# Halving the token range at the borders of sub-layers in a two-layer decoder trunk, and a last projection with 512 weight columns moving

## The chip, the cores and the metric

The kernel runs on one core of a Trainium2 chip. Its time is that of the device for one execution, in microseconds (us). Before the change three executions took 1195.2, 1195.86 and 1196.71 us, with a median of 1195.86 us.

## The reference

A trunk of two decoder layers for 256 tokens of 1024 features, with 16 learned meta tokens put ahead, so 272 tokens run through it. Each layer has three sub-layers: a feed-forward network, a token mixer, a second feed-forward network. Around each stands an RMS norm on either side:

```
h += 1/2 * post_norm(SwiGLU_1(pre_norm(h)))      # 1024 -> 2816 -> 1024
h +=       post_norm(Mixer(pre_norm(h)))
h += 1/2 * post_norm(SwiGLU_2(pre_norm(h)))
```

```
rms_norm(x, g) = x * rsqrt(mean(x*x) + 1e-6) * g        # over the 1024 features of a token
swiglu(x)      = (silu(x @ w_gate) * (x @ w_up)) @ w_down
```

The mixer of layer 0 ("ab") has retention heads and gated-delta heads, that of layer 1 ("cd") has window attention and stick-breaking heads. Each has one input projection (4104 or 2304 columns) and one output projection of 1024 by 1024. The meta tokens are dropped at the end. All is float32.

## The kernel before, in words

**Layout.** Activations are held transposed: features on the 128 partitions, tokens along the free dimension (`hT`, `yT`, `u_hi`, `u_lo` have 8 feature blocks of 272 tokens). A projection takes a block of 128 by 128 weights as the stationary operand and moves the tokens past it, so one matmul has 272 moving columns (256 in the last two sub-layers' ends, where the meta tokens are no longer needed).

**Precision.** Each float32 operand is split into two float32r parts. A product takes three matmuls: high weights with high input, high weights with low input, low weights with high input (`tile`, lines 1531 to 1533). Each of them loads its own 128 by 128 stationary block.

**Weights.** They are streamed in chunks of 1024 rows by 256 columns (a down projection has 22 row blocks, in `THIRDS` of 8, 7 and 7). SyncE's queue loads them into a ring of `NR` = 6 slots (`load`). ScalarE writes the high part into a ring of `NW` = 4 slots (`hi`, line 631). VectorE writes the low part over the loaded chunk (`lo`, line 1018). TensorE counts used chunks in `s_used`, which frees both rings. So the queues of ScalarE and VectorE hold chunk work (1.9 and 2.3 us a chunk) in a fixed order between the work on activations.

**A seam**, as this document calls the border between two sub-layers, goes as follows. The last projection has four blocks of 256 output columns, each with all tokens. After each block ScalarE squares it (`y_sq`) and copies it with its gain (`yT`), and VectorE adds the squares (`ss`). After the last block TensorE sums over the partitions with a matrix of ones (`post_norm_sum`, lines 1586 and 1588), ScalarE makes the inverse root (`inverse_root`, lines 669 and 670), VectorE scales `yT` and adds it to `hT` (`update_h`, lines 1066 and 1067), ScalarE makes `u_hi` (line 685), VectorE `u_lo` (line 1073). The next sub-layer's first chunks then take the feature blocks as they come (`first_tiles`, lines 1565, 1568 and 1569): two chunks at a time before "ffn" and "ab", one before "cd". The pre-norm's own root is not waited for: it is applied to the outputs later, and its sum of squares runs after the first chunks.

There are five seams: after ffn (k = 0), ab (1), ffn (2), ffn (3) and cd (4). The sixth sub-layer (k = 5, an ffn) ends the kernel: its post-norm runs as at a seam, then 16 transposes bring the result into token order (line 2080), ScalarE and VectorE copy it out of PSUM, and four stores follow.

**What sets the order.** Each engine has one instruction stream written out by hand, and semaphores that count tie them together. Nothing is planned at run time.

Of the kernel before, what the change touches and what calls it, by code (L numbers as in the profile page):

```python
# [28 lines left out]
P = 128  # L29
# [16 lines left out]
NDOWN = NBLK * NT  # L46
BANK = 512
# [26 lines left out]
AB_BANK = (0, 2, 4, 0, 2, 0, 2, 0, 2, 0, 2, 0, 2, 0, 0, 0)  # L74
# [18 lines left out]
CD_ORDER = [3, 5, 4, 6, 2, 0, 1, 7, 8]  # L93

# [49 lines left out]
def build(nc, a, c, out):  # L144
# [18 lines left out]
    with ctx:  # L163
# [34 lines left out]
        o_tok = at("o_tok", [P, 2, D], F32, arena)  # L198
        cw_tok = at("cw_tok", [4 * 12, P], F32, arena + 3 * D * 4 + P * 4)
        assert arena + 2 * KF * T * 4 <= nc.sbuf_usable_end  # L200
# [96 lines left out]
        s_ytile = sem("last_output_tile_but_one")  # L297
        s_ysq0 = sem("first_tile_squared")
# [12 lines left out]
        s_oT = sem("output_transposed")  # L311
        s_oa = sem("first_output_tile_copied")
        s_oc = sem("second_output_tile_copied")
# [155 lines left out]
        def rows(n):  # L469

            for kind, b, _, _ in subs:
                if b <= n < b + SIZES[kind]:
                    if kind == "ffn" and n - b >= 2 * NPAIR:
# [13 lines left out]
        def sum_bank(kind):  # L487

            return {"ffn": 3, "ab": 6, "cd": 7}[kind]
# [5 lines left out]
        def out_tokens(k):  # L495

            return slice(N_META if k >= len(subs) - 2 else 0, T)

# [20 lines left out]
        def _(sp):  # L519
# [7 lines left out]
            def load(n, src):  # L527
# [3 lines left out]
                dst = raw[:, n % NR, 0:rows(n) * CB].rearrange("p (k c) -> p k c", c=CB)  # L531
                sp.dma_start(dst, src).then_inc(s_raw[n % NR], 16)

            for k, (kind, b, layer, f) in enumerate(subs):
                if kind == "ffn":
# [17 lines left out]
                    load(b + 2 * NPAIR - 1, wu[:, :, FF - CB:FF])  # L553
                    for blk in range(NBLK):
# [34 lines left out]
            for g in range(2):  # L589
                cols = slice(g * BANK, (g + 1) * BANK)  # L590
                for t, copied in enumerate((s_oa, s_oc)):
                    sp.wait_ge(copied, g + 1)
                    sp.dma_start(out[0, t * P:(t + 1) * P, cols], o_tok[:, t, cols]).then_inc(s_out, 16)
# [27 lines left out]
        def _(act):  # L621
# [25 lines left out]
            def y_block(k, i, n):  # L647


                q, layer, blk = NBLK * k + i, subs[k][2], block_at(subs[k][0], i)  # L650
                if q >= 2:
                    act.wait_ge(s_ss, q - 1)
                last, tok = i == NBLK - 1, out_tokens(k)
                if last:
                    act.wait_ge(s_ytile, k + 1)
# [1444 lines left out]
```

## Time and profile before

| | |
|---|---|
| median of three runs | 1195.86 us |
| the profiled execution's own time | 1195.76 us |
| its span (first to last instruction) | 1193.8 us |
| TensorE matmul / weight load busy | 95% / 93% |
| VectorE / ScalarE busy | 60% / 46% |
| HBM read | 176 MB, 149 GB/s over the span |

The table is read so: TensorE does something almost all of the time, and the others have room on average. A matmul's record is longer than the distance between the starts of two matmuls, because they are pipelined. What a matmul costs in a dense stretch is that distance, called pitch here.

### The profile page before, as it was taken

To read this page: it belongs to the slowest core of one execution; us is meant where nothing else is said; L and a number is where in the kernel's file an instruction comes from. 1 tells how busy PE (TensorE), PEld (TensorE's weight loads), DVE (VectorE), ACT (ScalarE), POOL (GpSimd) and SP (SyncE) were. 2 spreads that over 40 slices of the span, in tenths; PEclk is the share of its full clock that TensorE was granted. 3 is DMA by queue.
4 is the path that set the end of the run, shared out by engine and by line. 5 is a ranking of instruction groups with operands and counts; after the bars stand their busy time and mean duration, and the time that the engine had idled before them with its cause. 6 is when DMAs were issued, how large, how long until landed. Compare 5 with 4: busy or idle time off the path is not lost.

```text
span 1193.8 us, 20098 instructions
## 1 busy us (share of the span) xinstructions
PE 1138.9 (95%) x8979; PEld 1113.5 (93%) x8979; DVE 714.5 (60%) x753; ACT 547.3 (46%) x623; POOL 8.7 (1%) x12
## 2 busy tenths in 40 slices
PE   5999999899999899999999999999899699999997
PEld 5999999789999789999998999999899498999996
DVE  5565644668784676656446656554757636756542
ACT  5534343456633565343434544344463545444441
POOL 0000000000000000000000000000001100000000
PEclk9999999899999999999999999999999789999998
DMA  8656557677432145555563655455264024555530
GB/s 253 189 170 195 168 173 164 129 154 139 91 107 71 36 142 181 174 177 167 167 195 106 212 177 177 164 164 176 90 218 130 1 88 156 181 178 189 177 128 36
DMA packets 175780, 178.70 MB, mean 150 GB/s; under 512 B 4912, under 2 KB 174400, under 8 KB 175696
## 3 DMA queue, kind: packets, MB, share of 16 engines
q1 hardware_dynamic: 175696, 177.44, 49.8%
q8 instruction: 70, 1.15, 0.4%
q14 instruction: 14, 0.11, 0.0%
HBM read 176.38 MB, written 1.05 MB: 149 GB/s over the span
## 4 chain that ended last, share of the span: by engine, by line
PE 90%; DVE 5%; ACT 2%; DMA 2%; issue 1%; SPq 0%; DVEq 0%; ACTq 0%
PE ps L1531 24%; PE ps L1533 24%; PE ps L1532 24%; PE ps L1601 8%; PE ps L1568 2%; PE ps L1596 2%; PE ps L1569 2%; PE ps L1565 2%; DMA raw<-ab_w_in 1%; DVE w_lo L1018 1%; DVE hT L1067 1%; DVE yT L1066 1%; ACT w_hi L631 0%; DMA g_tok<-norm_gains 0%; PE ps L1588 0%
## 5 line engine op out<-in xcount | busy, mean ns | idle before, releaser
L1531 PE MATMUL ps<-u_hi,w_hi 128*128 128x272 f32 (+1 forms) x1696 | 491.3, 290 | 0.0
L1533 PE MATMUL ps<-u_hi,w_lo 128*128 128x272 f32 (+1 forms) x1696 | 487.9, 288 | 0.0
L1532 PE MATMUL ps<-u_lo,w_hi 128*128 128x272 f32 (+1 forms) x1696 | 486.0, 287 | 0.0
L1018 DVE TENSOR_TENSOR w_lo<-raw,w_hi 128x2048 fp32r<-128x2048 f32 (+1 forms) x169 | 378.0, 2259 | 123.3 <-ACT w_hi L631 123.3
L631 ACT ACTIVATE w_hi<-raw 128x2048 fp32r<-128x2048 f32 (+1 forms) x169 | 314.8, 1870 | 178.3 <-PE ps L1533 164.5
L1531 PEld LDWEIGHTS ps<-u_hi,w_hi 128*128 128x128 f32 x1696 | 319.5, 188 | 1.8 <-issue 0.8
L1532 PEld LDWEIGHTS ps<-u_lo,w_hi 128*128 128x128 f32 x1696 | 319.4, 188 | 0.3
L1533 PEld LDWEIGHTS ps<-u_hi,w_lo 128*128 128x128 f32 x1696 | 319.4, 188 | 0.0
L1531 PE MATMUL ps<-hid_hi,w_hi 128*128 128x272 f32 (+1 forms) x704 | 201.5, 286 | 0.0
L1533 PE MATMUL ps<-hid_hi,w_lo 128*128 128x272 f32 (+1 forms) x704 | 201.2, 286 | 0.0
L1532 PE MATMUL ps<-hid_lo,w_hi 128*128 128x272 f32 (+1 forms) x704 | 200.9, 285 | 0.0
L1532 PEld LDWEIGHTS ps<-hid_lo,w_hi 128*128 128x128 f32 x704 | 132.7, 188 | 0.0
L1531 PEld LDWEIGHTS ps<-hid_hi,w_hi 128*128 128x128 f32 x704 | 132.4, 188 | 0.0
L1533 PEld LDWEIGHTS ps<-hid_hi,w_lo 128*128 128x128 f32 x704 | 132.3, 188 | 0.0
L1036 DVE TENSOR_TENSOR prod<-gates,ps 128x544 f32<-128x544 f32 (+1 forms) x44 | 31.4, 713 | 164.5 <-PE ps L1533 158.7
L638 ACT ACTIVATE gates<-gates 128x544 f32<-128x544 f32 (+1 forms) x44 | 28.7, 653 | 158.2 <-DVE gates L1026 158.2
L1568 PE MATMUL ps<-u_hi,w_hi 128*128 128x272 f32 (+1 forms) x176 | 53.3, 328 | 18.3 <-ACT u_hi L685 13.4
L1568 PEld LDWEIGHTS ps<-u_hi,w_hi 128*128 128x128 f32 x176 | 39.5, 224 | 21.4 <-issue 20.0
L1569 PE MATMUL ps<-u_hi,w_lo 128*128 128x272 f32 (+1 forms) x176 | 51.9, 320 | 0.0
L1026 DVE TENSOR_TENSOR gates<-ps,rstd 128x544 f32<-128x544 f32 (+1 forms) x44 | 31.4, 713 | 28.4 <-ACT rstd L670 23.4
L1569 PEld LDWEIGHTS ps<-u_hi,w_lo 128*128 128x128 f32 x176 | 39.5, 224 | 0.0
L644 ACT ACTIVATE hid_hi<-prod 128x544 fp32r<-128x544 f32 (+1 forms) x44 | 28.0, 636 | 24.2 <-DVE prod L1037 24.2
(291 smaller groups left out, 939.6 us busy)
## 6 DMA issues: line engine op xcount, KB each, us to landing
raw<-ffn_w_gate SPq DMA_DIRECT2D x44, 1024.0 KB, 5.4
raw<-ffn_w_up SPq DMA_DIRECT2D x44, 1024.0 KB, 5.3
raw<-ffn_w_down SPq DMA_DIRECT2D x32, 896.0 KB, 4.6
raw<-ffn_w_down SPq DMA_DIRECT2D x16, 1024.0 KB, 5.0
raw<-ab_w_in SPq DMA_DIRECT2D x16, 1024.0 KB, 13.7
raw<-cd_w_in SPq DMA_DIRECT2D x9, 1024.0 KB, 5.4
raw<-ab_w_out SPq DMA_DIRECT2D x4, 1024.0 KB, 5.1
raw<-cd_w_out SPq DMA_DIRECT2D x4, 1024.0 KB, 5.1
```

The costliest lines, as they stand in the source:

```text
L631: act.activation(w_hi[:, n % NW, 0:rows(n) * CB], raw[:, n % NR, 0:rows(n) * CB], ACT.Copy)\
L638: act.activation(g, g, ACT.Silu).then_inc(s_silu, 1)
L644: act.activation(hid_hi[:, slice(2 * j, 2 * j + 2), tok], prod[:, j % 2, :, tok], ACT.Copy)\
L1018: dve.tensor_tensor(dst, src, w_hi[:, n % NW, 0:rows(n) * CB].bitcast(F32), ALU.subtract)\
L1026: dve.tensor_tensor(gates[:, j % 2, :, tok], two(pair_banks(j), tok), rstd_two(1, tok), ALU.mult)\
L1036: step.done(dve.tensor_tensor(to, gates[:, j % 2, :, tok], two(pair_banks(j) + 2, tok), ALU.mult))
L1531: pe.matmul(o, wh, rhs_hi[:, kk, tok], start=first and kk == 0, stop=False)
L1532: pe.matmul(o, wh, rhs_lo[:, kk, tok], start=False, stop=False)
L1533: ins = pe.matmul(o, wl, rhs_hi[:, kk, tok], start=False, stop=last and kk == rows(n) - 1)
L1568: pe.matmul(o, wh, u_hi[:, kk, tok], start=kk == 0, stop=False, skip_group_check=True)
L1569: pe.matmul(o, wl, u_hi[:, kk, tok], start=False, stop=False, skip_group_check=True)
L1601: return pe.matmul(o, lhsT, rhs, start=start, stop=stop, skip_group_check=True)
```

## The change

At each of the five seams the tokens are cut into two halves of 136 (128 after "cd").

- The last output blocks go half by half. After a mixer these are the last two blocks (`last_blocks`), after an ffn the last block with its three thirds (`last_down_block`). Half 0 is finished first; then half 1 is computed while half 0 goes through its norm.
- The post-norm's sum, root, update and the making of `u_hi` and `u_lo` are done for each half. A sum has three matmuls in place of two.
- The first two chunks of the next sub-layer run over half 0 with all eight feature blocks, then over half 1. "cd" now starts with two chunks too. Banks of PSUM are given out anew for this.
- ScalarE and VectorE get a hand-written order for the seam (`seam`).
- The down projection of the last ffn is turned round (`last_down`): 128 tokens of the hidden activations are stationary and 512 weight columns move, so its result is in token order. Its chunks have 4 or 3 row blocks by 512 columns. The 16 transposes of `hT` move to its start, the gain comes as a broadcast row (`g_row`), the squares are summed by ScalarE's accumulator, and the last step is one multiply-add for each 512 columns.

The core of the diff:

```diff
+LAST_ROWS = ((0, 4), (4, 8), (8, 12), (12, 16), (16, 19), (19, 22))
...
+        def half_tokens(k, x):
+            tok = out_tokens(k)
+            n = (tok.stop - tok.start) // 2
+            return slice(tok.start + n * x, tok.start + n * (x + 1))
...
+            def seam(k):                                     # ScalarE
+                kind, n = subs[k][0], subs[k + 1][1]
+                t0, t1 = half_tokens(k, 0), half_tokens(k, 1)
+                if kind == "ffn":
+                    hi(n)
+                    hi(n + 1)
+                else:
+                    hi(n + 1)
+                    y_half(k, 2, 0, n - 2)
+                y_half(k, 3, 0, n - 1)
+                post_norm(k, 0)
+                input_hi(k + 1, 0, 0, 2, t0)
+                if kind != "ffn":
+                    y_half(k, 2, 1, n - 2)
+                hi(n + 2)
+                input_hi(k + 1, 0, 2, 4, t0)
+                y_half(k, 3, 1, n - 1)
+                input_hi(k + 1, 0, 4, 6, t0)
+                post_norm(k, 1)
+                input_hi(k + 1, 0, 6, 8, t0)
+                inputs_and_squares(k + 1, 1, t1)
+                pre_norm(k + 1)
...
-            def first_tiles(k, n, bank, count):
+            def first_tiles(k, n, bank):
...
+                for x in range(2 if k else 1):
+                    tok = half_tokens(k - 1, x) if k else tokens(k)
+                    for g in range(KD // 2 + 1):
...
+                                        pe.matmul(o, wh, u_hi[:, kk, tok], start=kk == 0, stop=False,
+                                                  skip_group_check=True)
...
+                        if k and x == 0 and g == 0:
+                            post_norm_sum(k - 1, 1)
...
+            def last_blocks(k, n):
+                kind = subs[k][0]
+                (a0, b0), (a1, b1) = HALF_BANK[kind][2], HALF_BANK[kind][3]
+                half_chunk(n, a0, u_hi, u_lo, half_tokens(k, 0)).then_inc(s_yt, 1)
+                half_chunk(n + 1, a1, u_hi, u_lo, half_tokens(k, 0)).then_inc(s_yt, 1)
+                pe.wait_ge(s_yc, ysq_at[k, 1, None])
+                half_chunk(n, b0, u_hi, u_lo, half_tokens(k, 1), between=lambda: post_norm_sum(k, 0)).then_inc(s_used, 1)
+                half_chunk(n + 1, b1, u_hi, u_lo, half_tokens(k, 1)).then_inc(s_used, 1)
...
+                third(0, 0, a_)
+                third(1, 0, a_)
+                pe.wait_ge(s_yc, ysq_at[k, 1, None])
+                third(0, 1, b_).then_inc(s_used, 1)
+                third(2, 0, a_).then_inc(s_yt, 1)
+                third(1, 1, b_, between=lambda: post_norm_sum(k, 0)).then_inc(s_used, 1)
+                third(2, 1, b_).then_inc(s_used, 1)
...
+            def last_down(f, b):                             # TensorE
+                for z in range(2):
+                    for i, (k0, k1) in enumerate(LAST_ROWS):
...
+                        for t in range(2):
+                            o, tok = ps[:, 2 * z + t, :], slice(N_META + t * P, N_META + (t + 1) * P)
+                            for kk in range(k0, k1):
...
+                                pe.matmul(o, hid_hi[:, kk, tok], wh, start=kk == 0, stop=False, skip_group_check=True)
+                                pe.matmul(o, hid_hi[:, kk, tok], wl, start=False, stop=False, skip_group_check=True)
+                                ins = pe.matmul(o, hid_lo[:, kk, tok], wh, start=False, stop=kk == KF - 1,
+                                                skip_group_check=True)
```

## Rows read from the trace of the kernel before

**Rows 1.** The page: busy time by engine, and the chain of waits by engine.

```profile
PE 1138.9 (95%) x8979; PEld 1113.5 (93%) x8979; DVE 714.5 (60%) x753; ACT 547.3 (46%) x623; POOL 8.7 (1%) x12
...
PE 90%; DVE 5%; ACT 2%; DMA 2%; issue 1%; SPq 0%; DVEq 0%; ACTq 0%
```

**Rows 2.** Timeline of the seam after "ab"; start us, us; idle and releaser in brackets.

```profile
433.12 0.73 PE L1586 MATMUL ps<-ss,ones 128*128 128x272 f32 x2
...
434.40 0.40 ACT L669 ACTIVATE lnv<-ps 128x272 f32<-128x272 f32 x1 [0.44 <-PE ps L1588]
...
436.24 0.52 ACT L685 ACTIVATE u_hi<-hT,gains 128x272 fp32r<-128x272 f32 x1 [0.98 <-DVE hT L1067]
...
436.91 0.36 PE L1568 MATMUL ps<-u_hi,w_hi 128*128 128x272 f32 x1 [2.54 <-ACT u_hi L685]
```

**Rows 3.** Chain of waits at the first seam; start us, us, what.

```profile
203.42 14.46 DMA raw<-ab_w_in
...
222.55 0.73 PE ps L1586 x2
...
226.57 0.57 PE ps L1568
```

**Rows 4.** TensorE's lines between 843 and 856 us, the seam before "cd".

```profile
L1568 PE MATMUL ps<-u_hi,w_hi 128*128 128x272 f32 x16 | 5.7, 372 | 3.2 <-ACT u_hi L685 3.2
```

**Rows 5.** Chain of waits at the seam after "cd".

```profile
987.67 0.70 PE ps L1586 x2
...
991.29 0.53 PE ps L1568
```

**Rows 6.** Windows: us, busy (instructions) of PE, PEld, DVE, ACT, POOL; granted clock, DMA.

```profile
60.00:160.00 100.00, 100.00 (x796) 100.00 (x795) 58.71 (x51) 39.61 (x33) 0.00 (x0) 1.00 0.55 175
...
1080.00:1180.00 100.00, 100.00 (x850) 100.00 (x849) 46.35 (x37) 38.31 (x36) 0.00 (x0) 1.00 0.42 137
...
223.31:230.14 6.83, 4.28 (x18) 3.60 (x17) 4.91 (x10) 2.81 (x6) 0.00 (x0) 0.50 0.77 168
438.35:441.77 3.42, 3.42 (x18) 3.42 (x17) 3.32 (x8) 1.88 (x5) 0.00 (x0) 0.50 0.00 0
```

**Rows 7.** Timeline of TensorE, stretches with 128 moving columns.

```profile
318.25 1.95 PE L1601 MATMUL ps<-XX,PP 128*128 128x128 f32 x16
320.03 0.39 PE L1601 MATMUL ps<-PP 128*128 128x128 f32 x2
```

**Rows 8.** Timeline of TensorE, matmuls with 16 moving columns.

```profile
895.80 0.37 PE L1601 MATMUL ps<-lm,masks 128*128 128x16 f32 x2
```

**Rows 9.** TensorE by form: busy us, mean ns of one, idle before.

```profile
L1601 PE MATMUL ps<-hT,w_ba 128*8 128x272 f32 x16 | 3.8, 393 | 0.0
...
L1601 PE MATMUL ps<-lm,masks 128*128 128x16 f32 x8 | 1.5, 262 | 0.0
...
L1985 PE MATMUL ps<-ident,sbv 128*128 128x128 f32 x12 | 1.5, 272 | 0.0
```

**Rows 10.** Timeline of weight loads (PEld) after a stop, at the full clock.

```profile
414.72 0.19 PEld L1596 LDWEIGHTS ps<-u_hi,w_hi 128*128 128x128 f32 x1 [1.88 <-DVE u_lo L1374]
414.83 0.19 PEld L1596 LDWEIGHTS ps<-u_lo,w_hi 128*128 128x128 f32 x1
```

**Rows 11.** The same after the first seam, at half the clock.

```profile
226.54 0.29 PEld L1568 LDWEIGHTS ps<-u_hi,w_hi 128*128 128x128 f32 x1 [3.23 <-issue]
...
226.70 0.33 PEld L1569 LDWEIGHTS ps<-u_hi,w_lo 128*128 128x128 f32 x1
```

**Rows 12.** Chain of waits at the end of the kernel.

```profile
1180.60 0.43 PE ps L1586 x2
...
1190.61 0.69 DVE o_tok L1517
```

**Rows 13.** By form: copies and products of 512 columns, and small operations.

```profile
L1003 ACT ACTIVATE o_tok<-ps 128x512 f32<-128x512 f32 x2 | 1.2, 598 | 6.5 <-PE ps L2080 6.5
...
L780 ACT ACTIVATE r<-r 128x1 f32<-128x1 f32 x1 | 0.2, 203 | 0.0
```

More of the change, by code:

```diff
@@ L998, in _ @@
                     cd(k, b)
-                post_norm(k, kind)
-            for g in range(2):
-                act.wait_ge(s_oT, 2 * g + 1)
-                act.activation(o_tok[:, 0, g * BANK:(g + 1) * BANK], ps[:, 2 + g, :], ACT.Copy).then_inc(s_oa, 1)
+                seam(k)
         @block.vector
@@ L1092, in make_input, with seam @@
                 dve.tensor_tensor(h_sq[:, 0, 0, :], h_sq[:, 0, 0, :], h_sq[:, 0, 1, :], ALU.add).then_inc(s_hadd, 1)
+            def seam(k):
+                kind, n = subs[k][0], subs[k + 1][1]
+                if kind == "ffn":
+                    lo(n)
+                    lo(n + 1)
+                else:
+                    lo(n + 1)
+                    add_squares(k, 2, 0)
+                for x in range(2):
+                    tok = half_tokens(k, x)
+                    dve.wait_ge(s_rstd, post_root(k, x))
+                    update_h(0, 1, tok)
+                    update_h(1, 2, tok)
+                    if x == 0 and kind != "ffn":
+                        add_squares(k, 2, 1)
+                    update_h(2, 4, tok)
+                    input_lo(k + 1, x, 0, tok)
+                    update_h(4, 6, tok)
+                    input_lo(k + 1, x, 1, tok)
+                    update_h(6, 8, tok)
+                    input_lo(k + 1, x, 2, tok)
+                    input_lo(k + 1, x, 3, tok)
+                lo(n + 2)
+                add_h_squares(k + 1)
+                lo(n + 3)
             def split_lo(half):
@@ L1512, in _ @@
                     cd(k, b)
-            make_input(len(subs), "none", 0)
-            for g in range(2):
-                dve.wait_ge(s_oT, 2 * g + 2)
-                dve.tensor_copy(o_tok[:, 1, g * BANK:(g + 1) * BANK], ps[:, 4 + g, :]).then_inc(s_oc, 1)
+                seam(k)
         @block.tensor
@@ L1904, in ab @@
                     ins.then_inc(s_used, 1)
-                for i in (2, 3):
-                    tiles(n + i, 2 * block_at("ab", i), u_hi, u_lo, final=i == 3)
+                last_blocks(k, n + 2)
             def cd(k, b):
@@ L2035, in cd @@
                             ins.then_inc(s_used, 1)
-                for i in (2, 3):
-                    tiles(n + i, 2 * block_at("cd", i), u_hi, u_lo, final=i == 3, tok=out_tokens(k))
+                last_blocks(k, n + 2)
             pe.wait_ge(s_const, 16)
```

442 lines of the change are left out of this document (276 added, 166 removed).

## Prediction

> **What bounds the kernel now.** I read the page first. TensorE's matmuls and its weight loads are both busy for over nine tenths of the span, and 90% of the chain of waits lies on TensorE [rows 1]: what adds TensorE time adds to the span, and what the other engines do counts only where TensorE stops for it. Next I read how the dense stretches run. A window of 100 us with 272 moving columns holds 796 matmuls, one with 256 columns holds 850 [rows 6]: a pitch of 0.1256 and 0.1177 us, at the full clock. Both are 0.46 ns a column, so at these widths the pitch goes with the columns.
>
> Then the stops. At the seam after "ab" the sums start at 433.12 and the first projection at 436.91 [rows 2], 3.79 us apart. The sums' own work is four matmul records of 0.227 each ((3.8 - 0.39) / 15, the same form with 272 columns of plain float32 [rows 9]), 0.92; 2.9 us stand still, in a chain of root, update and `u_hi`. The next seam, after the second ffn, repeats this pattern: 2.9 again. At the first seam the sums start at 222.55 and the projection at 226.57 [rows 3], 3.1 us beyond the sums. Ahead of them lies another 2.6 us, because ScalarE's queue sat behind a weight chunk that took 14.46 us to land, with the last block's squares behind it. Before "cd", TensorE waits 3.2 us for `u_hi` in three stops [rows 4], 3.5 with the sums' own gap. After "cd" the distance is 3.62 [rows 5] with 0.86 of sums, 2.8, and 0.4 ahead of the sums. Total: 5.7 + 2.9 + 2.9 + 3.5 + 3.2 = 18.2 us.
>
> A stop also costs clock. Behind each seam stands a stretch of 3.42 us (6.83 for the first) at a granted clock of 0.50, the 1.2 GHz level, and it holds 18 matmuls in 3.42 us where the full clock would do 27 [rows 6]. Half of the working part is lost: 1.8 for the first, about 1.7 for each of the others, 8.5 together. **The five seams cost 26.7 us.** The end costs more than a seam: the last projection ends at 1180.60 and the span at 1193.8, 13.2 us [rows 12].
>
> **Part 1: the halves keep TensorE fed.** After the change half 0's norm runs behind half 1's projection. The sum for half 0 is queued in the middle of a piece of half 1. At the pitch taken below, for an ffn 21 + 42 matmuls, 7 us, follow it ahead of the next sub-layer. The chain to be covered is root to `u_hi`, from 434.40 to 436.76 with 272 columns [rows 2], less than 2.4 us. Half 1's sum is queued behind the first 16 matmuls of the next sub-layer, 1.8 us after the last block ends; its squares need one ScalarE pass of half the columns. The queue there has half of a sub-layer's first chunks (80 matmuls, 9 us) to cover the second chain. What is queued in between is `hi(n + 2)` on ScalarE (1.9 us) and `lo(n + 2)` on VectorE (2.3 us, now after both halves' `u_lo`), and TensorE wants that chunk only after all 192 matmuls, some 21 us. At the first seam ScalarE now has two chunk splits ahead of the squares that were ordered earlier, and the last block lasts longer than the 14.46 us of that load, so that wait goes too. The moved evacuations of "ab" and "cd" have no stop in their places today. I count 26.7 as removed, and 1 us as left for small waits: **-25.7**. If the cover failed everywhere, the chain would come back at most as it is.
>
> **Part 2: the halves double the matmuls.** This is where I expect the result to be decided. A weight block is now loaded twice, for 136 columns each time. Matmuls that are split: 3 ffn seams with 22 x 2 x 3 = 132 in the last block and 8 x 4 x 3 = 96 in the first chunks, 684; the seam after "ab" with 96 + 96. That makes 876 with 272 columns. After "cd" it is 192 with 256 columns. They take 876 x 0.1256 + 192 x 0.1177 = 132.6 us now, and become 2136 matmuls of 136 or 128 columns.
>
> What does one of those cost? No float32r matmul under 256 columns is in the trace, so I bound it. From below: if the pitch still went with the columns, 0.46 ns x 136 = 0.063 us, and halving would be free. From above, if a short float32r matmul ran like plain float32, which has two records per product of 0.227 us for 272 columns: about 0.23 us for 136. Between these stand three rows. Sixteen records of plain float32 with 128 columns take 1.78 us to the next one, 0.111 each [rows 7]; their columns alone could explain that, since plain float32 takes two cycles a column. But two records with only 16 moving columns and a full stationary block last 0.37 together, where one lasts 0.26 [rows 8, 9]: their starts are 0.11 apart, with an eighth of the columns. So a matmul with a new 128-column stationary block does not follow faster than 0.11, however few columns move. And the load of a float32r block shows the same: after a stop, the second weight load starts 0.11 after the first [rows 10], though its own matmul has hardly begun. With 272 columns the load hides under 0.1256; with 136 it can't. I take **0.112 us** for a half. Then 2136 x 0.112 = 239.2, and **+106.6**. With 0.107 it is +96, with 0.118 +119.
>
> The Trainium skill, "TensorE: Matmul & The Clock Gate", section "LDWEIGHTS (loading the stationary operand)", gives columns divided by 1.2 as nanoseconds, 107 for 128 columns; the rows at 0.11 agree. The same page, section "Back-to-back issue gap", gives about 81 ns for a stream of loads and matmuls with 128 columns, which would give 173 us for the 2136 and a total near 1206 (an estimate from that page); no row here shows such a pitch.
>
> The ten sums cost three products in place of two, on half the columns: 6 records of 0.115 for each half, 1.38 a seam against 0.92: **+2.3**.
>
> **Part 3: the last projection and the end.** 528 matmuls of 256 columns (62.2 us) become 264 of 512. No row has 512 columns of float32r; at 0.46 ns a column the pitch is 0.236 and the sum is the same, **0**. A pitch of 2.4 GHz per column without any addition would give 0.213 and -6. The transposes are no longer behind the end but in the projection: 16 records of (1.5 - 0.27) / 11 = 0.11 [rows 9], **+1.8**. The tail becomes: last matmul's drain 0.15, ScalarE's square of 512 columns 0.60, VectorE's small add 0.2, its product with the gain row 0.69 (ScalarE's two small passes of 0.20 hide under it), two multiply-adds of 0.69, and what follows the last copy today, from 1191.30 to 1193.8, 2.5 [rows 12, 13]. That is 5.5 in place of 13.2: **-7.7**. Token tile 0 ends 2 us earlier and has VectorE free again in time.
>
> **Sum**, against the profiled execution: 1193.8 - 25.7 + 106.6 + 2.3 + 1.8 - 7.7 = 1271.1 us of span, with the 2.0 around it 1273. That execution took 1195.76 and the median is 1195.86, so nothing is to be shifted. Forecast: **1273 us**, slower by 77.
>
> **Rivals.**
>
> *The weight load hides* (chance 0.10). The floor of 0.11 binds plain float32 only, and the load of float32r is quick: halves at 0.063, 134.6 us in place of 132.6. Then the change does what its shape suggests: 1195.8 - 25.7 + 2 + 2.3 + 1.8 - 7.7 = 1168.5. For it: two passes of weights belong to a plain float32 product, one to float32r. Against it: rows 10. This is the case on the other side. It turns at a pitch of (132.6 + 29.3) / 2136 = 0.076 us.
>
> *The load is partly hidden* (0.05), at 0.08 to 0.10: 1205 to 1247. Its price per matmul lies between the two ends above. The 81 ns of the Trainium skill's page named above would fall here.
>
> *The clock falls in the halves* (0.08). The array moves columns for 57 of 112 ns there, and after the seams of today the clock stood at 0.50 when TensorE had been idle. At 1.2 GHz 136 columns take 0.113, so the halves themselves lose little if the columns bind, but the full-width work behind them starts cold, 1.7 us at five seams: 1283. If the load slows with the clock (the second load starts 0.16 after the first at the low clock [rows 11]), the halves cost 2136 x 0.05 more, 1390.
>
> *Short float32r runs like plain float32* (0.05): 2136 x 0.23 = 491, so 1273 + 252 = 1525. Nothing in the trace speaks for it but that the form isn't there.
>
> The forecast itself has 0.72.
>
> **The numbers.** The main case reaches from 0.107 (1262) to 0.118 (1286), with up to 10 us more if the seams keep part of their stops, and down to 1247 from the case beside it. I put the range at 1240 to 1300; it leaves out the free halves, the plain-float32 case and most of the rest, about 2 in 10. A change of 0.2%, 2.4 us, is about what a measurement of this kernel tells from none. Faster by more than that is the hidden load, 0.10, and a little of the case beside it, 0.01: 0.11. Slower: 0.88. Between: 0.01.
>
> **What the changed kernel's profile would show.** A form with 128x136 moving columns, 876 x 2 times, and one with 128x128 in the projections, 384 times, at a pitch of 0.11: windows of a seam must hold 9 matmuls per us, not 8 (floor gone would be 16). No stop over 1 us at a seam, and the granted clock at 1.00 throughout. A span in which TensorE is 98% busy and does more. The last store within 6 us of the last matmul, and 264 matmuls of 512 columns 0.236 apart. I am wrong if a seam's window shows over 13 matmuls per us, or if the low clock appears inside the halves.

## The result, and the profile after

The changed kernel took **1281.65 us** (median of 4 runs, 1279.29 to 1283.21) against 1196.28 for the kernel before (4 runs on the same chip, 1195.2 to 1197.95). The ratio is 1.0706 [1.0689, 1.0723]: 7% slower. The forecast was 1273 with a range of 1240 to 1300. The profiled execution took 1280.28 with a span of 1278.2; the sum of the prediction was made for a span and gave 1271.1.

The page after, span, busy time and the chain of waits by engine, beside [rows 1]:

```profile
span 1278.2 us, 21939 instructions
...
PE 1234.0 (97%) x9819; PEld 1203.5 (94%) x9819; DVE 720.9 (56%) x834; ACT 558.3 (44%) x688; POOL 8.7 (1%) x12
...
PE 93%; DVE 4%; ACT 1%; issue 1%; DMA 0%; SPq 0%; DVEq 0%
```

TensorE is busier than before, 97% in place of 95%, and the kernel is slower. It has 95 us more of busy matmul time. A busy share says whether an engine waits, not whether it does useful work.

Windows of the kernel after: a dense stretch with 272 columns, then the five seams, then the last projection. Columns: us; busy time and instructions of PE, PEld, DVE, ACT, POOL; granted clock; DMA share; GB/s:

```profile
100.00:200.00 100.00, 100.00 (x798) 100.00 (x797) 51.88 (x43) 42.08 (x35) 0.00 (x0) 1.00 0.57 175
...
204.00:254.00 50.00, 50.00 (x450) 50.00 (x449) 24.04 (x46) 19.11 (x37) 0.00 (x0) 1.00 0.71 92
438.00:480.00 42.00, 42.00 (x378) 42.00 (x377) 24.49 (x50) 18.85 (x41) 0.00 (x0) 1.00 0.26 83
653.00:703.00 50.00, 50.00 (x450) 50.00 (x449) 24.02 (x46) 19.35 (x37) 0.00 (x0) 1.00 0.27 85
877.00:927.00 50.00, 50.00 (x450) 50.00 (x449) 23.88 (x46) 18.81 (x36) 0.00 (x0) 1.00 0.20 64
1052.00:1095.00 43.00, 43.00 (x388) 43.00 (x386) 24.50 (x50) 19.26 (x43) 0.00 (x0) 1.00 0.27 87
1213.00:1269.00 56.00, 56.00 (x253) 45.83 (x252) 21.99 (x12) 20.92 (x19) 0.00 (x0) 1.00 0.32 110
```

Compare the first line with the next: 798 matmuls in 100 us at full width, 450 in 50 us at half width. A window also counts the matmuls that lap over its ends, so its count is a little high; from start to start they are 0.126 and 0.112 us apart. Half of the columns saves a ninth of the time, and there are twice as many matmuls. All five seams run through: 100% busy, a granted clock of 1.00, the low clock of [rows 6] gone.

TensorE by form in the changed kernel (busy us, mean ns of one, idle before). The 136-column form and the 512-column form are the ones that the prediction had to price without a row:

```profile
L1684 PE MATMUL ps<-hid_hi,w_hi 128*128 128x136 f32 x264 | 72.8, 276 | 0.0
...
L1810 PE MATMUL ps<-w_hi,hid_hi 128*128 128x512 f32 x88 | 34.6, 393 | 0.0
```

The end, from the chain of waits of the changed kernel (start us, us, what), beside [rows 12]:

```profile
1270.43 0.25 PE ps L1812
...
1270.70 0.70 ACT y_sq L1079 x2
...
1272.22 1.41 DVE yT L1619 x2
...
1273.71 0.61 DVE yT L1614
...
1275.10 0.66 DVEq L172
```

The last matmul of all and what follows it on ScalarE, from the timeline (start us, us):

```profile
1272.35 0.40 PE L1812 MATMUL ps<-w_hi,hid_lo 128*128 128x512 f32 x1
...
1272.78 0.60 ACT L1079 ACTIVATE y_sq<-ps 128x512 f32<-128x512 f32 x1 [0.73 <-PE ps L1812]
```

The last matmul starts at 1272.35, so 5.9 us remain of 13.2. The chain doesn't pass through that matmul. It goes through token tile 0, whose last matmul starts at 1270.27: VectorE is held by tile 0's two multiply-adds until 1273.6. Tile 1's squares are summed at 1273.5, so its wait for VectorE is 0.1 us at most.

So far all is as forecast. What was not stands inside "cd", behind its seam. TensorE's waits of the changed kernel between 930 and 994 us (us in total, times, longest):

```profile
PE ps L1684 <- DVE cq L1575: 4.4, 1, 4.4
PE ps L1684 <- DVE sbq L1575: 1.9, 1, 1.9
PE ps L1684 <- DVE sbk L1575: 1.8, 1, 1.8
```

The kernel before has no wait at all in the same stretch of the projection (856 to 925 us) but one of 0.8 at its end. The low clock also appears twice in this stretch, near 954 and near 988 us; a window of the second, columns as above:

```profile
988.20:991.20 3.00, 3.00 (x16) 3.00 (x15) 2.97 (x3) 0.00 (x0) 0.00 (x0) 0.50 0.00 0
```

I cut both traces at the same instructions and set the terms of the prediction against each stretch. The first two cuts, first in the kernel before, then in the changed one (TensorE's timeline):

```profile
847.40 0.36 PE L1568 MATMUL ps<-u_hi,w_hi 128*128 128x272 f32 x1 [2.54 <-ACT u_hi L685]
...
918.48 1.16 PE L1601 MATMUL ps<-kdup,cq 64*128 64x128 f32 x16 [0.82 <-DVE sbv L1444]
```

```profile
906.06 0.28 PE L1729 MATMUL ps<-u_hi,w_hi 128*128 128x136 f32 x1
...
996.03 1.16 PE L1827 MATMUL ps<-kdup,cq 64*128 64x128 f32 x16 [0.82 <-DVE sbv L1575]
```

| stretch (us) | before | after | difference | by the prediction's terms |
|---|---|---|---|---|
| start to the first matmul of "cd" | 847.4 | 906.1 | +58.7 | +58.4 |
| from there to the end of the "cd" projection | 71.1 | 90.0 | +18.9 | +7.7 |
| from there to the output projection of "cd" | 46.0 | 44.2 | -1.8 | 0 |
| the rest | 229.3 | 238.0 | +8.7 | +10.1 |

The last column is made so. First stretch: 780 split matmuls at 2 x 0.112 - 0.1256 and three sums of 0.46, less 19.5 of stops and clock, and less 0.2 because at the seam before "cd" only half 0's sum (0.69 for 0.92) stands ahead of the cut. Second: 96 such matmuls and half 1's sum of 0.69, less the 2.4 that remain of this seam's stops and clock. Fourth: 192 with 256 columns, a sum, less 4.9 for the seam after "cd", and Part 3. The 1 us left for small waits is in none of them. The first stretch agrees within what it varies by: in a kernel in which nothing there was changed (below) it took 846.0 in place of 847.4. The second line stands out. **Some 11 us there are in no term of the prediction**; 1.8 of them come back in the stage behind. The experiments ask two things: is the price of a half what I say it is, and what are these 11.

### The profile page after: what moved, and what is told of

It is laid out like the page before. It is cut to its first block, busy times and chain, and to the rows that moved or that the text cites. A ratio compares the mean times of both kernels' runs of the same rounds, so it can differ in the third digit from the quotient of the medians.

```text
span 1278.2 us, 21939 instructions
## 1 busy us (share of the span) xinstructions
PE 1234.0 (97%) x9819; PEld 1203.5 (94%) x9819; DVE 720.9 (56%) x834; ACT 558.3 (44%) x688; POOL 8.7 (1%) x12
## 4 chain that ended last, share of the span: by engine, by line
PE 93%; DVE 4%; ACT 1%; issue 1%; DMA 0%; SPq 0%; DVEq 0%
PE ps L1684 23%; PE ps L1686 23%; PE ps L1685 22%; PE ps L1827 7%; PE ps L1729 3%; PE ps L1731 3%; PE ps L1726 3%; PE ps L1794 2%; PE ps L1812 2%; PE ps L1811 2%; PE ps L1810 2%; DVE w_lo L1136 1%; DMA g_tok<-norm_gains 0%; ACT w_hi L686 0%; PE ps L1754 0%
## 5 line engine op out<-in xcount | busy, mean ns | idle before, releaser
L1684 PE MATMUL ps<-u_hi,w_hi 128*128 128x272 f32 (+3 forms) x1744 | 505.6, 290 | 8.1 <-DVE cq L1575 4.4
L1686 PE MATMUL ps<-u_hi,w_lo 128*128 128x272 f32 (+3 forms) x1744 | 501.6, 288 | 0.0
L1685 PE MATMUL ps<-u_lo,w_hi 128*128 128x272 f32 (+3 forms) x1744 | 499.7, 287 | 0.0
L1136 DVE TENSOR_TENSOR w_lo<-raw,w_hi 128x2048 fp32r<-128x2048 f32 (+2 forms) x169 | 377.9, 2258 | 145.8 <-ACT w_hi L686 145.7
L686 ACT ACTIVATE w_hi<-raw 128x2048 fp32r<-128x2048 f32 (+2 forms) x169 | 314.7, 1870 | 193.9 <-PE ps L1686 166.3
L1684 PEld LDWEIGHTS ps<-u_hi,w_hi 128*128 128x128 f32 x1744 | 330.4, 189 | 10.3 <-DVE cq L1575 4.6
L1686 PEld LDWEIGHTS ps<-u_hi,w_lo 128*128 128x128 f32 x1744 | 330.4, 189 | 0.0
L1729 PE MATMUL ps<-u_hi,w_hi 128*128 128x136 f32 (+2 forms) x352 | 83.3, 281 | 5.4 <-DVE w_lo L1136 5.4
L1731 PE MATMUL ps<-u_hi,w_lo 128*128 128x136 f32 (+2 forms) x352 | 82.9, 280 | 0.0
L1729 PEld LDWEIGHTS ps<-u_hi,w_hi 128*128 128x128 f32 x352 | 68.8, 195 | 5.5 <-issue 5.5
L1731 PEld LDWEIGHTS ps<-u_hi,w_lo 128*128 128x128 f32 x352 | 68.8, 195 | 0.0
L1726 PE MATMUL ps<-u_lo,w_hi 128*128 128x136 f32 (+2 forms) x352 | 45.1, 276 | 0.0
```

The lines of the kernel that those rows point to most:

```text
L686: act.activation(w_hi[:, n % NW, 0:rows(n) * CB], raw[:, n % NR, 0:rows(n) * CB], ACT.Copy)\
L1136: dve.tensor_tensor(dst, src, w_hi[:, n % NW, 0:rows(n) * CB].bitcast(F32), ALU.subtract)\
L1684: pe.matmul(o, wh, rhs_hi[:, kk, tok], start=first and kk == 0, stop=False)
L1685: pe.matmul(o, wh, rhs_lo[:, kk, tok], start=False, stop=False)
L1686: ins = pe.matmul(o, wl, rhs_hi[:, kk, tok], start=False, stop=last and kk == rows(n) - 1)
L1726: ins = pe.matmul(o, wh, u_lo[:, kk, tok], start=False, stop=kk == KD - 1, skip_group_check=True)
```

## The experiments

Every comparison is with the kernel before on the same chip (medians 1196.29 to 1197.37), with 4 to 6 runs of each changed kernel and 7 to 11 of the kernel before, unless said otherwise.

### The last part alone

The kernel before with only the last projection turned round:

```diff
+LAST_ROWS = ((0, 4), (4, 8), (8, 12), (12, 16), (16, 19), (19, 22))
...
+                    if k == len(subs) - 1:
+                        last_down(f, b)
+                        break
...
+                        for t in range(2):
+                            o, tok = ps[:, 2 * z + t, :], slice(N_META + t * P, N_META + (t + 1) * P)
...
+                                pe.matmul(o, hid_hi[:, kk, tok], wh, start=kk == 0, stop=False, skip_group_check=True)
...
-            make_input(len(subs), "none", 0)
```

> The kernel before with the turned last down projection alone; all seams as before, no halves. Theory A (the halves carry the whole loss, the last projection is a gain of its own): the tail after the last matmul falls from 13.2 to 5.8 us as in the changed kernel, 264 matmuls of 512 columns at the 0.222 us seen there (270 in 60 us) take 58.7 in place of 62.2, and the transposes add 1.8: -9.1, so about 1187 us against 1196, ratio 0.992. Rival B (the last part gains nothing or loses because its chunks or the transposes hold something up): 1195 or more. If B holds, the halves cost about 10 us less than A says.

Measured: 1188.56 us (1187.42 to 1189.28), ratio 0.9936 [0.992, 0.9953]: 8.2 us faster than the kernel before. The end of its chain of waits (start us, us, what):

```profile
1177.56 0.25 PE ps L1679
```

It has the same shape as in the changed kernel, where the line at 1270.43 stands for this one: 7.7 us from it to the end of the span at 1185.3. The 0.222 us in the expectation came from a window that holds the transposes too; from start to start the matmuls of 512 columns are 0.231 apart in both kernels. So Part 3 is a gain that stands alone, and the rest of the change, the halves with their new orders, costs some 93 us beside it (1281.65 - 1188.56).

### The first seam's squares ahead of a weight chunk

[Rows 3] show ScalarE's queue behind a load of 14.46 us. This kernel is the one above, with the splitting of that chunk moved behind the making of the next inputs:

```diff
                         for t in range(NT):
-                            hi(n + t + 3)
+                            if (k, blk, t) != (0, NBLK - 1, NT - 1):
+                                hi(n + t + 3)
...
+                if k == 1:
+                    hi(b + 2)
```

(VectorE's low parts likewise.)

> The kernel of e1_last_down_only, and at the first seam the third weight chunk of ab is split after the inputs of ab are made and no longer ahead of the last block's squares. Theory A: the 2.6 us ahead of the sums at the first seam came from the 14.46 us load in ScalarE's queue; they go, and with them half of the first seam's long stretch at the low clock (6.83 us to 3.42, about 0 to 1.7 us of work): 2.6 to 4.3 us less than e1, about 1183.5. Rival B: the chunk is now late for the third projection of ab and the stop moves there: within 1 us of e1.

Measured: 1187.26 us (1186.2 to 1187.49), ratio 0.9922 [0.9905, 0.9938]. This is the fastest kernel of the study, but it is only 1.3 us below the one it builds on, and the two intervals overlap. TensorE at the first seam, first of the kernel above, then of this one (start us, us, what, idle before):

```profile
218.96 0.29 PE L1598 MATMUL ps<-hid_hi,w_lo 128*128 128x272 f32 x1
221.19 0.73 PE L1651 MATMUL ps<-ss,ones 128*128 128x272 f32 x2 [1.94 <-DVE ss L1102]
...
224.92 0.56 PE L1633 MATMUL ps<-u_hi,w_hi 128*128 128x272 f32 x1 [2.55 <-ACT u_hi L706]
```

```profile
219.90 0.29 PE L1604 MATMUL ps<-hid_hi,w_lo 128*128 128x272 f32 x1
220.02 0.62 PE L1657 MATMUL ps<-ss,ones 128*128 128x272 f32 x2
...
223.94 0.56 PE L1639 MATMUL ps<-u_hi,w_hi 128*128 128x272 f32 x1 [2.54 <-ACT u_hi L706]
```

The stop ahead of the sums is gone, as meant: from the last block's last matmul to the next projection it is 4.0 us in place of 6.0, the whole 1.9. The block itself ends 0.9 us later, which isn't the edit's doing: the two profiled executions are 1.0 apart already at the first matmul of the first projection (17.88 and 18.85), behind a wait of 7.4 and 8.4 us for the gains to land. The stretch at the low clock is 6.8 us long in both. So the stop went and the clock that theory A counted on didn't come back: 1.3 us in place of 2.6 to 4.3. The 1.9 of stop are not seen whole in the end, but 0.6 is within what the runs vary by.

### The price of a half, with the same weights

In the kernel before, the second down block of three ffns runs its two token halves back to back with the same stationary block. The second half's product goes to a bank that nothing reads:

```diff
+                                pe.matmul(ps[:, bank + m + 2 * x, 136 * x:136 * x + 136], w_, r_[:, kk, 136 * x:136 * x + 136],
+                                                start=first and kk == 0 and j == 0, stop=last and kk == rows(n) - 1 and j == 2,
...
+                            if blk == 1 and k < 4:
+                                twice(b + 2 * NPAIR + NT * blk + t, 2 * blk, hid_hi[:, k0:k1, :], hid_lo[:, k0:k1, :],
```

> The kernel before; in the second output block of the ffn down projections at k = 0, 2 and 3 each matmul of 272 columns becomes two of 136 columns back to back with the same stationary block, half 1 into another bank. No seam is touched. The half-1 result of that block is left out of the output. 396 matmuls become 792. Theory A (every matmul pays its own load of 0.112 us, the same block again or not): 396 x (0.224 - 0.1256) = +39.0, so 1235 us, 9 matmuls per us in those blocks. Rival B (a load of the block that is already there is free or hidden, so the price is of changing the block): pitch 0.063 for the second half; +10 to +20 us, 1206 to 1216. Rival C (the chunks now last longer and the loads and splits gain nothing, but other engines hold it up): over 1240.

Measured: 1234.16 us (1233.89 to 1235.03), ratio 1.0318 [1.0299, 1.0337]: +37.4 for 396 matmuls turned into 792, 0.0945 each. A window of this kernel inside such a block:

```profile
172.00:200.00 28.00, 28.00 (x254) 28.00 (x252) 6.75 (x4) 5.89 (x5) 0.00 (x0) 1.00 0.32 104
```

254 matmuls in 28 us at the full clock; from start to start they are 0.112 apart, as in the seams. There is no seam, no norm and no changed order here, so the cost of the halves is a property of the short matmul. That its stationary block is the one that was just there makes no difference. But the row counts 252 weight loads beside the 254 matmuls: the same block is loaded again for the second half. What a half would cost without that second load, no run shows.

### The price over the width

In the kernel before, six down blocks move fewer columns; the other columns are left out:

```diff
+WIDTH = {(0, 1): slice(0, 240), (0, 2): slice(0, 208), (2, 1): slice(0, 176), (2, 2): slice(0, 136),
+         (3, 1): slice(0, 64), (3, 2): slice(0, 16)}
```

> The kernel before; in six output blocks of ffn down projections the matmuls move fewer columns: 240, 208, 176, 136, 64 and 16 of 272. The other columns of those blocks are left out. Count of matmuls unchanged, 132 each. Theory A (pitch is the larger of 0.46 ns a column and a floor of 0.112 us that the weight load sets): 0.112 us for 208, 176, 136, 64 and 16 alike, 0.112 to 0.115 for 240. Rival B (a part that goes with the columns is left under the floor, as 0.04 + 0.46 ns a column): 16 columns below 0.06. Total under A: 132 x (0.0126 x 5 + 0.011) = about 10 us less than before, 1186; under B 1150 or less. The granted clock under A: it may fall in the blocks of 64 and 16 columns, where the array moves columns for 27 and 7 of 112 ns; a fall would show as a pitch at 0.11 or above with a granted clock of 0.50.

Measured: 1211.56 us, one run: slower, with less to compute, and 25 us over theory A. Windows of this kernel, in order 240, 176 and 136 columns, then 64 before and after the clock fell, then 16:

```profile
172.00:186.00 14.00, 14.00 (x128) 14.00 (x127) 6.78 (x4) 6.58 (x6) 0.00 (x0) 1.00 0.62 206
...
587.00:600.00 13.00, 13.00 (x119) 13.00 (x118) 6.51 (x4) 6.09 (x6) 0.00 (x0) 1.00 0.67 217
601.00:615.00 14.00, 14.00 (x127) 14.00 (x127) 7.23 (x5) 6.58 (x6) 0.00 (x0) 1.00 0.63 201
788.00:792.00 4.00, 4.00 (x39) 4.00 (x38) 1.27 (x2) 3.14 (x4) 0.00 (x0) 1.00 0.68 229
795.00:810.00 15.00, 15.00 (x72) 15.00 (x72) 4.05 (x2) 1.85 (x2) 0.00 (x0) 0.50 0.37 127
812.00:838.00 26.00, 26.00 (x124) 26.00 (x123) 7.22 (x5) 5.95 (x5) 0.00 (x0) 0.50 0.37 117
```

Two readings. First, some 9 matmuls per us at every width from 240 down to 136: the starts are 0.112 apart. It is a floor, flat over the width; with 272 columns the pitch is 0.126 and with 256 it is 0.118 [rows 6], so the floor is left between 240 and 256 columns. Second, in the blocks of 64 and 16 columns the granted clock falls to 0.50 although TensorE is busy for 100% of the time, and the matmuls come 0.213 apart. It stays there from 792.8 to 844.0 us. Half of these 51 us is lost, about what the run has over theory A. The timeline of TensorE in the 16-column block:

```profile
813.01 0.36 PE L1533 MATMUL ps<-hid_hi,w_hi 128*128 128x16 f32 x1
813.23 0.36 PE L1534 MATMUL ps<-hid_lo,w_hi 128*128 128x16 f32 x1
```

Sixteen columns at 1.2 GHz (0.013 us) explain nothing like 0.213. What stands there is the floor, twice as long at half the clock.

### The changed kernel again

> The changed kernel again, on the chip of the next two: 1281 us, ratio 1.070.

Measured on the chip of the next two: 1279.5 us (1277.96 to 1283.17), ratio 1.0693 [1.067, 1.0716].

### First chunks over all tokens

The changed kernel, with the last blocks still in halves but the next sub-layer's first two chunks over all tokens at once:

```diff
-                for x in range(2 if k else 1):
-                    tok = half_tokens(k - 1, x) if k else tokens(k)
+                if k:
+                    post_norm_sum(k - 1, 1)
+                for x in (1,) if k else (0,):
+                    tok = tokens(k)
```

> The changed kernel, but the next sub-layer's first two chunks run once over all tokens, after both halves' norms; the last blocks stay halved. 480 matmuls fewer (384 of them of 272 columns). Theory A (every split matmul costs 0.098 to 0.106 us net, and the stops it hides cost about 3 us and 1.7 us of clock at a seam): -47.9 + 5 x 4.7 = -24, so 1257 us, with a stop of 2 to 3 us and a low-clock stretch of 3.4 us at each of the five seams. Rival B (the halves cost less than their count says because they absorb other waits): 1275 or more. It is also 1188.6 (the kernel with the last projection alone) + 588 x 0.0984 + 2.3 of sums + 8 to 11 of cd's new stops = 1257 to 1260.

Measured: 1259.64 us (1258.58 to 1261.74), ratio 1.0525 [1.0506, 1.0543]; 19.9 below the changed kernel on the same chip. The seam after "ab" of this kernel in TensorE's timeline, and a window behind the stop:

```profile
459.80 0.60 PE L1731 MATMUL ps<-u_hi,w_hi 128*128 128x272 f32 x1 [2.89 <-ACT u_hi L743]
```

```profile
458.40:465.20 6.80, 5.40 (x24) 5.40 (x25) 6.42 (x21) 4.32 (x11) 0.00 (x0) 0.50 0.28 98
```

The stops are back, 2.9 for `u_hi` and 0.3 ahead of the sums at each of the five seams, 15.7 in all. Behind this one 24 matmuls run at 0.227 in place of 0.126, 2.4 more; behind the first seam it is as much, behind the other three the low clock lasts half as long, with 12 to 15 matmuls each. That is 9 us of clock, and **25 for the five seams**. On the other side 384 matmuls of 272 and 96 of 256 columns are whole again, 47.7. The difference is 23, measured 19.9. Of the 3 between, 2.1 lie in the stage behind the "cd" projection, which takes 46.3 us here and 44.2 in the changed kernel. So both parts of the trade are priced in this one kernel, to within some 3 us. It also shows that halving the last blocks buys nothing by itself. Beside the kernel with the last part alone (1188.56) this one is 71 slower. Of that, 58 are the split last blocks, 2.3 the sums, and most of the remaining 10 lies in the "cd" projection.

The "cd" projection, with no split matmul left in it, takes 79.7 us here and 71.1 before. So of the 11 us that the prediction lacks in this stretch, 8.6 are there without split matmuls, in a kernel that keeps the changed order in "cd".

### Copies of "cd" ahead of the low parts

My first reason was VectorE's new order in "cd", where a chunk's copy out of PSUM stands behind the next chunk's low part:

```diff
-                    if 1 < st < CD_CHUNKS:
+                    if st == 2:
                         lo(b + st + 2)
...
                     ins.then_inc(s_cdc, 1)
+                    if 2 < st < CD_CHUNKS:
+                        lo(b + st + 2)
```

> The changed kernel; in cd's input projection VectorE scales a finished chunk out of PSUM before it makes the low part of a later weight chunk, from the third chunk on, where it did the two in the other order. Theory A (the 8 us by which the prediction was short are the three new stops of TensorE in cd, 1.9 + 1.8 + 4.4 us behind VectorE's copies, and the low clock after two of them): these stops fall under 0.5 us each and the low-clock stretches near 954 and 988 us go; 8 to 11 us less, about 1271. Rival B (the copies are late for another reason, the weight chunk that ScalarE got 6 us late): the stops stay, within 2 us of the changed kernel. Rival C (the low parts are now what TensorE waits for): stops of the same length on the low parts, within 3 us.

Measured: 1280.37 us (1277.51 to 1281.83), ratio 1.0688 [1.0664, 1.0713]: no change, where 8 to 11 us were expected. The theory fell. TensorE's waits of this kernel between 930 and 1000 us, and a window behind the stop:

```profile
PE ps L1829 <- DVE sbv L1575: 5.1, 1, 5.1
```

```profile
987.00:1006.00 19.00, 17.61 (x76) 15.45 (x77) 7.22 (x11) 3.28 (x17) 0.00 (x0) 0.50 0.04 15
```

The three stops are gone and one has taken their place, behind the projection, and the clock stays low for 19 us after it. The projection is 7.4 us shorter than in the changed kernel (82.6 for 90.0) and the stage behind it 8.9 longer (53.1 for 44.2). Time had been moved, not saved. The order on VectorE decides where the stop falls; what makes the last copy late must lie ahead of it.

### The sum of "cd" earlier, alone and with the copies

In the changed kernel the squares of `hT` are added by 921.3, but their sum over partitions waits in TensorE's queue until the third chunk. The root comes at 932.4, and the first copy behind it. VectorE and ScalarE of the changed kernel (start us, us, what, idle before):

```profile
920.81 0.44 DVE L1196 TENSOR_TENSOR h_sq<-h_sq 128x272 f32<-128x272 f32 x1
...
932.82 0.72 DVE L1575 TENSOR_TENSOR sbq<-ps,rstd 128x544 f32<-128x544 f32 x1 [9.37 <-ACT rstd L732]
```

Nine us of waiting for `rstd` looked like the cause. The edit puts the sum inside the first chunks:

```diff
                             post_norm_sum(k - 1, 1)
+                        if x == 1 and g == 2 and subs[k][0] == "cd":
+                            pre_norm_sum(k, "cd")
...
-                tiles(b + 2, CD_BANK[2], u_hi, u_lo, between=lambda: pre_norm_sum(k, "cd"))
+                tiles(b + 2, CD_BANK[2], u_hi, u_lo)
```

> The changed kernel; in cd the pre-norm's sum runs inside the first two chunks (half 1, behind the third pair of feature blocks) in place of the middle of the third chunk. The squares were ready at 921.2 us in the changed kernel, the sum ran at about 931 and VectorE's first copy at 932.8; now the root should be there at 926 and the first copy right behind the first chunks, at 928.4. Theory A (after the root, VectorE's queue of copies, low parts and stick-breaking work is what bounds cd's input projection, and starting with two chunks has put the root one chunk later): all of that queue starts 4.4 us earlier, so 4 to 8 us less, 1273 to 1277 us (ratio 1.064 to 1.067). Rival B (TensorE bounds cd's input stage and the stops come from the order of the copies alone): within 2 us of the changed kernel, stops unchanged. Rival C (the early sum makes TensorE wait for the squares): a stop at the sum, slower.

Measured: 1282.41 us (1281.26 to 1283.41), ratio 1.0714 [1.07, 1.0729]: no change. TensorE's waits of this kernel between 930 and 1000 us:

```profile
PE ps L1684 <- DVE cq L1575: 4.4, 1, 4.4
PE ps L1684 <- DVE sbk L1575: 3.7, 1, 3.7
```

The same with the copies first, in one kernel:

> Both edits: the early sum and the copies ahead of the low parts. Theory A: the stop of 5.1 us that the copies-first kernel had behind the projection shrinks to under 1 us, and the 20 us at the low clock behind it go; 8 to 11 us less than the changed kernel, 1269 to 1273 us (ratio 1.061 to 1.064). Rival B: the 5 us stop stays, 1278 or more.

Measured: 1280.8 us (1279.77 to 1281.3), ratio 1.0699 [1.0684, 1.0713]: no change again. The one stop behind the projection is still 5.1 us (TensorE's waits of this kernel, 930 to 1000 us):

```profile
PE ps L1831 <- DVE sbv L1575: 5.1, 1, 5.1
```

That the idle time for `rstd` was idle time of VectorE, and not of the engine that bounds, I should have weighed more. What ends the stop stands in the chain of waits. Of the kernel with the early sum (start us, us, what):

```profile
940.72 2.75 PE ps L1829 x21
...
943.48 1.63 ACT zs L989
...
945.13 1.66 ACT lb L991
...
948.50 1.93 ACT w_hi L686
...
950.44 2.29 DVE w_lo L1136
952.74 0.65 DVE sbk L1575
```

Read it backwards. The copy of `sbk` waits for a chunk's low part, that for its high part, and ScalarE makes the high part only after three passes of 1.65 us over the scores, which start when TensorE has made the scores, at 943.5. The changed kernel makes the scores after the fourth and sixth chunk; the kernel before made them after the third and fifth. While ScalarE does the 5 us of scores, the weight chunks behind it stand still, and one chunk later TensorE has no slack left for that.

### The scores back in their place

The changed kernel, with the scores and their sums again where the kernel before has them, with the sum over partitions early, and once more with it in its late place:

```diff
                 pe.wait_ge(s_rstd, pre_root(k))
+                stick_scores(0)
                 for n in range(3, CD_CHUNKS):
...
-                    if n in (3, 5):
-                        stick_scores(n // 4)
-                    if n == 6:
+                    if n == 4:
+                        stick_scores(1)
+                    if n == 5:
                         stick_sums(0)
```

> The kernel with the early sum, and in cd the stick-breaking scores stand again behind the third and fifth chunk and the first sums behind the sixth, as before the change (they had moved one chunk back, because the first two chunks now hold the four banks that the scores need until they are copied out). Theory A (the chain scores, ScalarE's three passes, VectorE's passes is what the later chunks' copies and splits queue behind; it started one chunk of 6 us late): the stops of 3.7 and 4.4 us go, cd's input projection up to the first window scores falls from 87.6 to about 80 us (71.1 before, plus 96 x 0.098, less the seam's stops inside it), and the time by 7 to 9 us to 1273 to 1275, ratio 1.064. Rival B (VectorE's total work in that stage is the bound, wherever the scores stand): the stop moves to another place, within 2 us of 1282. Rival C (TensorE now waits for the two copies before the scores): a stop of 1 to 3 us there.

Measured, with the early sum: 1272.51 us (1271.37 to 1273.17), ratio 1.0637 [1.0622, 1.0652]. That is 9.1 below the changed kernel's 1281.65 and 7.0 below its 1279.5 of the second measurement; the profiled spans are 1269.3 and 1278.2. By the ratios (1.0637 against 1.0706 and 1.0693) it is 7 to 8 us. Of TensorE's waits of this kernel between 880 and 1020 us the one that belongs to the projection:

```profile
PE ps L1829 <- DVE sbv L1575: 0.8, 1, 0.8
```

No `cq` and no `sbk` any more, and the 0.8 for `sbv` is the one the kernel before has too.

> The changed kernel with the scores and sums of cd back in their places of before, but the pre-norm's sum still in the third chunk. Theory A: TensorE waits about 3 us at the scores for the second copy (937.5 us against the third chunk's end near 934.5), and the later stops go: 3 to 6 us less than the changed kernel, 1275 to 1278. Rival B: no change, 1280 or more.

Measured, with the late sum: 1278.09 us (1277.52 to 1278.64), ratio 1.0682 [1.0666, 1.0698]. TensorE's waits of this kernel, 930 to 1000 us:

```profile
PE ps L1827 <- DVE sbk L1575: 2.8, 1, 2.8
```

Now the early scores wait for copies whose `rstd` is late. So both edits are needed, and each alone gives little or nothing: the early sum alone 0 (1282.41), the scores alone 1 to 4 (1278.09), together 7 to 9 (1272.51). The "cd" projection, from its first matmul, took 90.0, 90.0, 85.6 and 79.1 us in these four kernels (the changed one, early sum, early scores, both). The prediction's terms give 78.8 for it, so with both edits nothing is missing there. Between the first and the last lie 10.9, of which 2.0 come back in the stage behind it (46.2 us for 44.2).

## Why the prediction was right, and where it was not

**What bounds the kernel**: right. TensorE's matmul busy time grew by 95 us and the time by 85, while VectorE and ScalarE hardly changed.

**Part 1, the seams' stops, -25.7**: right. None of the five windows has a stop, and the clock is 1.00 in them. The kernel with whole first chunks gives the price from the other side: 25 us of stops and clock came back. The 1 us that I left for small waits wasn't needed at the seams: the stretch up to "cd" came out at +58.7 where the terms give +58.4. One size in the sum was a little high. The 18 matmuls in 3.42 us are a window's count; by their starts some 75 matmuls of the kernel before ran at the low clock behind the seams, each 0.10 longer, which is 7.6 us and not 8.5.

**Part 2, 0.112 us for a half, +106.6**: right, and it decides the result. The measured pitch is 0.1117, so 2136 matmuls take 238.6 against 239.2. The flat floor from 240 to 136 columns shows what the bound from below (0.063) got wrong and what [rows 8] and [rows 10] had shown in the kernel before: a stationary block costs 0.11, whatever moves over it. Repeating the same block, with a second load of it, gives nothing back, which I had not asked.

**Part 3, 0 for the pitch, +1.8, -7.7**: right to within 1.4 us. The pitch of 512 columns is 0.231 and not 0.236, so the projection gained 1.3. The tail is 5.9 and not 5.5: the last result is squared 0.43 us after its matmul starts, where I had taken 0.15, and ScalarE reads its accumulator for another 0.2. Alone the part was worth 8.4 in span, where these terms sum to 5.9: the stretch that it touches gave 7.3, and 1.1 lay ahead of the output projection of "cd", where that kernel is unchanged.

**The step that failed**, though the total fell in the range, is one sentence of Part 1: "The moved evacuations of 'ab' and 'cd' have no stop in their places today." That is true of the trace before, and it says nothing of the places they were moved to. For "ab" it did no harm. In "cd" the change also starts with two chunks, so its root comes later, and it makes the scores one chunk later; the prediction has no term for either. Three passes of ScalarE over the scores (5 us) then fall where weight chunks are due, and TensorE stops 8.1 us in three places, with the low clock behind two of them. Cost: 11 us in that stretch, 9 with what comes back behind it. The kernel with both edits takes 7 to 9 back and has no stop there, which settles it for the pair of places; that it goes by way of ScalarE's passes is read from one chain of waits and not tested by itself. The first three explanations I tried (VectorE's order, the late root, both) fell. The stretches of the table miss by 0.3, 11.2, -1.8 and -1.4 us, and the 1 us for small waits wasn't needed; that this closes the sum from 1271.1 to 1278.2 is so by construction. The -1.8 and -1.4 hide part of the 11.2, which is luck. The -1.8 lies in a stage whose mean granted clock was 0.85 and not 0.78, and why it was I did not settle.

**The rivals.** *The weight load hides* and *partly hidden* are out: 9.0 matmuls per us at half width, where the first needs 16. The Trainium skill, "TensorE: Matmul & The Clock Gate", section "Back-to-back issue gap", has about 81 ns for a stream of loads and matmuls with 128 columns; the float32r stream with 128 and 136 columns here has 111.7, and the measurement decides. *Short float32r runs like plain float32* is out by the same windows. *The clock falls in the halves* is out for 136 columns, and yet it was a real danger: at 64 columns it fell with TensorE never idle. I had asked for a fall after idle time; the widths show that full business isn't enough.

**Could the halves have paid?** By these numbers hardly, at this width; this is reckoned and was not tried. To cover a chain of c us behind half 1, c us of its matmuls are needed, and the same matmuls of half 0 are then split too: 2c us for what takes c x 0.1256 / 0.1117 = 1.12c whole. That loses 0.88c, once on each side of the seam. With the 2.4 us of the chain [rows 2] it is 4.2, and 0.46 for the sums, against a stop of 2.9 and a clock loss of 1.7 (1.5 by the starts). The least possible split comes out even at best. The change splits 52 us a seam after an ffn (456 halves at 0.1117 and the sums), where this least is some 10.

## What to carry to other kernels

Before cutting the moving side of a matmul, find the floor that its stationary load sets (here 0.112 us for 128 by 128 of float32r, left between 240 and 256 columns): any two pieces below it cost double the floor, and what they cover must be worth that. When instructions are reordered on one engine, cost them at the new place, and for every engine that hands to it: no stop in the old place is no evidence. When removing a wait moves the time nowhere and a new wait appears behind it, follow the chain one engine further instead of editing the next queue.

## What the runs showed of the hardware that I had not expected

- The floor of a 128-column stationary block is the same when the block is the one just used and is loaded again: 0.112 us in the window with repeated blocks.
- The granted clock fell to 0.50 with TensorE 100% busy, when matmuls had moved 64 columns each; it held 1.00 for tens of us at 136 columns. At 0.50 the floor was 0.213 us in place of 0.112, so the load goes with the clock.
- 512 moving columns of float32r come 0.231 us apart, 0.451 ns a column, where 272 and 256 have 0.46.
